# Attention scores of a pair of heads made together, the queries' low parts on halves of the array's rows

## The chip, the cores and the metric

The kernel runs on all 8 cores of one Trainium2 chip, without communication between them. The metric is the device time of the slowest core in microseconds (us). A trace is of one execution, on the slowest of its cores. A line number such as L833 is a line of the kernel before.

## What is computed

One inference step of a hybrid decoder layer: RMSNorm, one input projection into q, k, v (8 heads of 64) and u, vm (a gated spatial MLP), attention, merge, output projection, gated ConvFFN, per-layer embedding, final norm. The change is in the attention over the prompt of 2048 tokens, which is of the stick-breaking kind:

```python
def stick_breaking(q, k, v, sb_bias, q_pos, k_pos):
    z = jnp.einsum('bqhd,bkhd->bhqk', q.astype(jnp.float32), k.astype(jnp.float32)) * (HEAD_DIM_SB ** -0.5)
    z = z + sb_bias.astype(jnp.float32)[None, :, None, None]
    mask = k_pos[None, :] < q_pos[:, None]
    log_1mb = jnp.where(mask, jax.nn.log_sigmoid(-z), 0.0)
    suffix = lax.cumsum(log_1mb, axis=3, reverse=True) - log_1mb
    a = jnp.where(mask, jnp.exp(jax.nn.log_sigmoid(z) + suffix), 0.0)
    o = jnp.einsum('bhqk,bkhd->bqhd', a, v.astype(jnp.float32))
```

## The kernel before

Each core owns 256 tokens of the prompt as queries and goes through all 2048 as keys, in 8 tiles of 256, the own tile first. It projects keys and values of each tile itself, so the attention loop holds the projections of the next tile beside the scores of this one. A **unit** n is one head of one tile: 64 units, n = 8 j + head, with pair p = head // 2 and e = head % 2.

TensorE's program is one list in the order in which the loop writes it (L1063 to L1091). Step n holds, in this order: the scores of unit n, half of a head's share of the projection of tile j + 1 (24 matmuls of 256 columns for keys in heads 0 to 3, 12 of 512 for values in heads 4 to 7, both halves together), the turns of unit n - 2 (four transposes of the weights), the other half of the projection, at n below 4 a chunk of the MLP's mixing, what is due in banks 2 and 7 by a fixed table of steps (the tokens of the halo, the decode rows, the row norms: `BANK2`, `BANK7`, L292 to L301), and at even n the value sums of a pair (L894). In the last tile (n from 56) halves of the output projection (`mlp_half`) stand where the projections were.

Between scores and turns a unit goes through ScalarE (two sigmoids of the whole bank, L1331 and L1334), VectorE (a reverse scan for each of two query tiles, L1657) and GpSimd (the product, L596). ScalarE and VectorE copy the turned weights out of bank 3 in turn. Each of these engines runs its own list in the order of n.

All large products are made in fp32r from high and low parts: the high part is the value rounded to fp32r, the low part what is left. For the scores, `keys[b][:, p, e, :]` holds on the 64 rows of head e the high part of the keys and on the other 64 rows the low part of the same keys. `q_hi[:, p, e, :]` holds the high part of the queries of that head on both halves of the rows, `q_lo[:, p, e, :]` the low part on both halves. One matmul over 128 rows with `q_hi` thus gives high x high and high x low, one with `q_lo` low x high and low x low. For each unit and each of its two query tiles of 128 (i), `scores` (L823 to L839) issues these two, 256 columns wide, into the half i of bank n % 2; in the own tile (j = 0) a bf16 matmul adds the mask. Scores of unit n wait until unit n - 2 has been read out of the bank (`z_out`).

VectorE makes `q_lo` ahead of the loop (L1614 to L1617): for each head of the pairs two subtractions, one for each half of the rows. Then come two pairs of small copies (L1622, L1623) and the low parts of the VM weights (`low_in`, L1528), for which TensorE waits at the start of its VM chunks (L781 to L797). ScalarE writes `q_hi` at L1300.

The program has other instructions that use part of the array. `tile_position` gives the first row and column of the part; without it, it follows from the operands. The value sums use halves of the columns, the halo's scores (L904) quarters of the columns, `few_turns` at n = 37 a quarter of the rows (L946), and `root_row(0)` 8 rows with all 128 columns (L712 to L714) behind full ones (L707).

Of the kernel before, what the change touches and what calls it, by code (L numbers as in the profile page):

```python
# [7 lines left out]
F32R = mybir.dt.float32r  # L8
BF16 = mybir.dt.bfloat16
I32 = mybir.dt.int32  # L10
ALU = mybir.AluOpType
# [4 lines left out]
P = 128  # L16
BANK = 512
SEQ, DM, D_SB, D_MLP, D_FF, PLE = 2048, 1024, 512, 512, 2816, 256
HEADS, HD, PAIRS = 8, 64, 4
PAGES, PHYS = 16, 160  # L20
DEC = 4
OWN = SEQ // CORES
HALO, STATE = 2, 2
N = HALO + OWN + STATE + DEC
OWN0, DEC0 = HALO, HALO + OWN + STATE
KD = DM // P
TILE = 256
# [30 lines left out]
UNITS = HEADS * TILES  # L58
# [6 lines left out]
def f32(ap):  # L65
    return ap.bitcast(F32)


def build_program():
    nc = bass.Bass("TRN2", target_bir_lowering=False)  # L70
# [16 lines left out]
    columns = dram_in("columns", [P, P])  # L87
# [22 lines left out]
    def at(name, offset, shape, dt=F32):  # L110
        return nc.alloc_sbuf_tensor_at(name, list(shape), dt, offset=offset)
# [5 lines left out]
    KB = 4 * CHUNK  # L117
# [3 lines left out]
    r_q = region(4 * KB)  # L121
# [38 lines left out]
    ident_b = small("ident_b", [P, P], BF16)  # L160
    far_b = small("far_b", [P, TILE], BF16)
# [28 lines left out]
    q_all = at("q_all", r_m, [P, PAIRS, N])  # L190
# [4 lines left out]
    sq_mlp = at("sq_mlp", r_p + 2 * KB + 256, [P, PAIRS, N])  # L195

    q_hi = at("q_hi", r_q, [P, PAIRS, 2, TILE], F32R)
    q_lo = at("q_lo", r_q + 2 * KB, [P, PAIRS, 2, TILE], F32R)
    keys = [at(f"keys{b}", r_ks + 2 * b * KB, [P, PAIRS, 2, TILE], F32R) for b in range(2)]
    v = [at(f"v{b}", r_v + b * KB, [P, 2, BANK]) for b in range(2)]  # L200
    v_dec = at("v_dec", r_v + 2 * KB, [DEC, BANK])
# [42 lines left out]
    bank = [ctx.enter_context(nc.psum_tensor(f"bank{n}", [P, BANK], F32)) for n in range(8)]  # L244
    bank = [b[:, :] for b in bank]
# [4 lines left out]
    def sems(names):  # L250
# [15 lines left out]
    q_ready, q_used, q_out, q_hi_done, q_lo_done, u_ready, u_used, u_out, u_done, vm_ready, vm_used, vm_done = sems(  # L266
        "q_ready q_used q_out q_hi_done q_lo_done u_ready u_used u_out u_done vm_ready vm_used vm_done")
    ws_masked, mixed_ready, mixed_biased, om_done, mix_squared, mix_added, mix_summed, om_scaled = sems(
        "ws_masked mixed_ready mixed_biased om_done mix_squared mix_added mix_summed om_scaled")
    keys_hi, keys_lo, z_ready, rest_out, z_out, carry_set, scanned, weighed, carried = sems(  # L270
        "keys_hi keys_lo z_ready rest_out z_out carry_set scanned weighed carried")
# [134 lines left out]
    def unit(n):  # L406
        j, head = n // HEADS, n % HEADS
        return j, head // 2, head % 2

    with ctx, nc.Block() as block:  # L410
# [267 lines left out]
        def _(pe):  # L678
# [50 lines left out]
            for c in range(4):  # L729
                for kk in range(2):  # L730
# [3 lines left out]
                    for mt in range(4):  # L734
                        last = split(bank[mt][:, OWN0:N], *rows_of(K0 + c, kk, mt * P, mt * P + P), *x_of(0, k, OWN0, N), k == 0, k == KD - 1)
# [3 lines left out]
            for c in range(4):  # L739
# [3 lines left out]
                for kk in range(2):  # L743
                    k = 2 * c + kk
                    wait_w(V0 + c, kk)
                    for tt in range(2):
                        last = split(bank[5 + tt], *x_of(0, k, OWN0 + tt * P, OWN0 + (tt + 1) * P), *rows_of(V0 + c, kk), k == 0, k == KD - 1)
# [3 lines left out]
            for k in range(KD):  # L751
                last = decode_rows(bank[4], V0 + k // 2, k)
            last.then_inc(v_dec_ready, 1)

            for c in range(4):
                for kk in range(2):
                    k = 2 * c + kk
                    wait_w(Q0 + c, kk)
                    for mt in range(4):
                        if k == 0:  # L760
                            pe.wait_ge(k_out, mt + 1)
                        last = split(bank[mt][:, 0:N], *rows_of(Q0 + c, kk, mt * P, mt * P + P), *x_of(0, k, 0, N), k == 0, k == KD - 1)
# [18 lines left out]
            for c in range(4):  # L781
                for kk in range(2):
                    k = 2 * c + kk
                    wait_w(VM0 + c, kk)
                    for g, (t, a, b) in enumerate(((1, P, TILE), (0, OWN0, OWN0 + P), (0, OWN0 + P, OWN0 + OWN), (0, DEC0, N))):
# [4 lines left out]
                        if g == 3:  # L790
                            last = decode_rows(bank[g], VM0 + c, k)
# [29 lines left out]
                last.then_inc(mixed_ready if c % 2 else bank7_ready, 1)  # L821

            def scores(n):  # L823
                j, p, e = unit(n)
                z = bank[n % 2]
                if n == 0:
                    pe.wait_ge(q_lo_done, 4)
                    pe.wait_ge(far_made, 1)
                pe.wait_ge(*((vm_done, n + 1) if n < 2 else (z_out, n - 1)))
                pe.wait_ge(keys_lo, 4 * j + 2 * (p // 2) + e + 1)  # L830
                for i in range(2):
                    out, tokens, held = z[:, i * TILE:(i + 1) * TILE], slice(i * P, (i + 1) * P), keys[j % 2][:, p, e, :]
                    nc.tensor.matmul(out, q_hi[:, p, e, tokens], held, start=True, stop=False)  # L833
                    last = nc.tensor.matmul(out, q_lo[:, p, e, tokens], held, start=False, stop=j > 0)  # L834
                    if j == 0:

                        masked = slice(0, TILE) if i == 0 else slice(P, TILE)
                        last = nc.tensor.matmul(out[:, masked], ident_b[:, :], far_b[:, 0:TILE - i * P], start=False, stop=True)
                last.then_inc(z_ready, 1)  # L839

            def wait_bank_5_6(g):

# [219 lines left out]
            pe.wait_ge(ident_loaded, 16)  # L1062
            for n in range(UNITS + 3):  # L1063
                j, head = n // HEADS, n % HEADS
                if n < UNITS:
                    scores(n)
                if n < UNITS - HEADS:
                    project(j + 1, head, 0)
                elif n < UNITS:
                    mlp_half(head)  # L1070
                if 2 <= n < UNITS:
                    turns(n - 2)
                if n < UNITS - HEADS:
                    project(j + 1, head, 1)
                if n < 4:
                    mix_chunk(n)
                in_bank2(n)
                in_bank7(n)
                if n == UNITS:
                    turns(n - 2)  # L1080
                    sb_half(4, (0,))
                    sb_half(0, (0,))
                    sb_half(1, (0,))
                if n == UNITS + 1:
                    turns(n - 2)
                    sb_half(2, (0, 1))
                    for mt in (4, 0, 1):
                        sb_half(mt, (1,))
                    sb_half(3, (0, 1))
                if n >= 4 and n % 2 == 0:  # L1090
                    sums((n - 4) // 2)  # L1091
# [38 lines left out]
            for j in range(1, JF):  # L1130
                for side in range(2):
                    n = UP0 + 2 * j + side
# [390 lines left out]
        def _(dve):  # L1523
# [86 lines left out]
            for e in range(2):  # L1610
                rows = slice(HD * e, HD * e + HD)
                if e == 1:
                    low_in(U0 + 3)
                for half in range(2):  # L1614

                    dve.wait_ge(q_hi_done, 2 * e + 2)
                    nc.vector.tensor_tensor(q_lo[HD * half:HD * half + HD, :, e, :], q_all[rows, :, OWN0:OWN0 + OWN], f32(q_hi[rows, :, e, :]), ALU.subtract).then_inc(q_lo_done, 1)  # L1617
            dve.wait_ge(few_q_set, 1)
            dve.wait_ge(q_out, 4)
            for e in range(2):  # L1620
# [15 lines left out]
            def merge_chunk(c):  # L1636
                dve.wait_ge(*((mixed_ready, c // 2 + 1) if c % 2 else ready(f"mix{c}")))
                dve.wait_ge(mixer_loaded, 16 * 2)
                dve.wait_ge(q_lo_done, 4)
                dve.wait_ge(few_q_set, 3)  # L1640
                z = bank[4 if c % 2 else 7]
                before = BIASED[c] - (2 if c % 2 == 0 else 3)
                for a, b, first in ((0, OWN0 + P, 0), (OWN0 + P, OWN0 + OWN, HALO), (OWN0 + OWN, N, HALO + P)):
                    last_even = c % 2 == 0 and b == N
                    nc.vector.tensor_tensor(omT[:, c, a:b], z[:, a:b], bs[:, c, first:first + b - a], ALU.add).then_inc(bank7_out if last_even else mixed_biased, 1)
                dve.wait_ge(mixed_biased, BIASED[c])
                if c % 2 == 0:
                    dve.wait_ge(*left(f"mix{c}"))
                dve.wait_ge(u_done, c + 1)
                nc.vector.tensor_tensor(omT[:, c, :], omT[:, c, :], u[:, c, :], ALU.mult).then_inc(om_done, 1)  # L1650
# [412 lines left out]
```

## Time and profile before

| | us |
|---|---|
| median of 3 runs | 643.91 (643.07 to 644.11) |
| the profiled execution, its own time | 643.29 |
| span of its slowest core, core 1 | 641.7 |
| spans of the eight cores | 637.8 to 641.7 |
| attention loop, first scores to last value sums | 87 to 395 |

The span runs from the first instruction's start to the last one's end. The profile lists busy time by engine; PE is TensorE's matmuls and PEld its weight loads, which overlap them. A matmul's record lasts longer than the distance to the next one, because matmuls are pipelined; what it takes in a row of its kind is read from the starts. An fp32 matmul leaves two records, an fp32r one a single one. In a timeline row the columns are start, duration from the first to the last of the merged ones, engine, line, operation with tiles, rows*columns of the array, shape, and count; idle time ahead of it and what ended it stand in brackets.

### The profile page before, as it was taken

The numbers are of one execution on the slowest core, as the hardware profiler recorded it, in microseconds if no ns is written. First come the engines' busy times: TensorE is split into PE (matmuls) and PEld (weight loads), VectorE is DVE, ScalarE is ACT, GpSimd is POOL, SyncE is SP. The second block draws the span as 40 slices with busy tenths as digits, with TensorE's granted clock in tenths as the row PEclk, the third lists the DMA queues.
The fourth block names the chain that finished last, engine by engine and source line by source line (L and its number), as shares of the span: only waits on it lengthen the run. The fifth ranks groups of instructions, "written<-read, shape, count | busy, mean of one in ns | idle before, by whom it ended". The sixth has DMA issues, their size and how long they took to land.

```text
span 641.7 us, 14698 instructions; the slowest of 8 cores (637.8 to 641.7 us)
## 1 busy us (share of the span) xinstructions
PE 619.6 (97%) x4753; PEld 554.8 (86%) x4753; DVE 441.7 (69%) x707; ACT 365.7 (57%) x596; POOL 262.3 (41%) x422
## 2 busy tenths in 40 slices
PE   3999999999999999999999999999999999999995
PEld 3979688898887878879778888999999999999994
DVE  2569527747848678675857996789888778454564
ACT  3759255457465564655636775666555557444454
POOL 0021014466638578446833573435445443000011
PEclk9999999899999999999999999999999999999998
DMA  8965530042412516106133210876665556666401
GB/s 212 330 210 141 156 118 34 0 166 65 135 54 64 180 35 197 34 7 225 34 135 132 102 52 1 257 236 183 180 188 177 190 173 189 176 190 169 130 2 67
DMA packets 31353, 85.48 MB, mean 133 GB/s; under 512 B 3968, under 2 KB 12032, under 8 KB 31152
## 3 DMA queue, kind: packets, MB, share of 16 engines
q1 hardware_dynamic: 28720, 76.16, 38.2%
q0 software_dynamic: 2560, 8.39, 4.3%
q8 instruction: 41, 0.67, 0.4%
q14 instruction: 32, 0.26, 0.1%
HBM read 82.35 MB, written 2.18 MB: 132 GB/s over the span
## 4 chain that ended last, share of the span: by engine, by line
PE 83%; DVE 6%; issue 4%; DMA 3%; SPq 2%; ACT 1%; POOL 1%; DVEq 0%; ACTq 0%; POOLq 0%
PE bank L680 21%; PE bank L682 21%; PE bank L681 21%; PE bank L894 4%; PE bank L879 4%; PE bank L833 3%; DVE rest L1657 2%; DMA w_land<-weights 2%; PE bank L834 2%; SPq L416 1%; DVE keys L1568 1%; PE bank L918 1%; DMA s_land<-weights 1%; PE bank L929 1%; PE bank L958 1%
## 5 line engine op out<-in xcount | busy, mean ns | idle before, releaser
L596 POOL TENSOR_TENSOR beta<-beta,rest 128x512 f32<-128x512 f32 x64 | 78.1, 1221 | 114.7 <-DVE rest L1657 113.1
L1657 DVE TENSOR_TENSOR_SCAN rest<-rest 128x256 f32<-128x256 f32 x128 | 97.4, 801 | 36.3 <-ACT rest L1331 32.7
L680 PE MATMUL bank<-hn_hi,b_hi 128*128 128x262 f32 (+1 forms) x416 | 119.2, 287 | 0.0
L682 PE MATMUL bank<-hn_hi,b_lo 128*128 128x262 f32 (+1 forms) x416 | 118.0, 284 | 0.0
L681 PE MATMUL bank<-hn_lo,b_hi 128*128 128x262 f32 (+1 forms) x416 | 117.8, 283 | 0.0
L1534 DVE TENSOR_TENSOR b_lo<-b_land,b_hi 128x1024 fp32r<-128x1024 f32 x84 | 102.0, 1234 | 15.1 <-ACT b_hi L1227 15.1
L1331 ACT ACTIVATE rest<-bank,minus_bias 128x512 f32<-128x512 f32 x64 | 44.2, 690 | 78.9 <-PE bank L834 58.1
L680 PE MATMUL bank<-x_hi,w_hi 128*128 128x256 f32 (+1 forms) x256 | 76.0, 297 | 9.9 <-DVE w_lo L1528 9.9
L1227 ACT ACTIVATE b_hi<-b_land 128x1024 fp32r<-128x1024 f32 x84 | 84.0, 1049 | 0.0
L681 PEld LDWEIGHTS bank<-hn_lo,b_hi 128*128 128x128 f32 x416 | 78.5, 189 | 0.2
L680 PEld LDWEIGHTS bank<-hn_hi,b_hi 128*128 128x128 f32 x416 | 78.2, 188 | 0.4
L682 PEld LDWEIGHTS bank<-hn_hi,b_lo 128*128 128x128 f32 x416 | 78.1, 188 | 0.0
L682 PE MATMUL bank<-x_hi,w_lo 128*128 128x256 f32 (+1 forms) x256 | 73.1, 286 | 0.0
L681 PE MATMUL bank<-x_lo,w_hi 128*128 128x256 f32 (+1 forms) x256 | 73.1, 285 | 0.0
L680 PEld LDWEIGHTS bank<-x_hi,w_hi 128*128 128x128 f32 x256 | 49.5, 193 | 10.2 <-issue 10.2
L680 PE MATMUL bank<-w_hi,x_hi 128*128 128x512 f32 x128 | 53.5, 418 | 0.0
L661 POOL COPY last_rows<-temp 128x2 f32<-128x2 f32 x22 | 22.2, 1007 | 70.6 <-DVE temp L1852 70.6
L681 PE MATMUL bank<-w_lo,x_hi 128*128 128x512 f32 x128 | 50.7, 396 | 0.0
L682 PE MATMUL bank<-w_hi,x_lo 128*128 128x512 f32 x128 | 50.7, 396 | 0.0
L681 PE MATMUL bank<-f_lo,b_hi 128*128 128x262 f32 x176 | 50.0, 284 | 0.0
L680 PE MATMUL bank<-f_hi,b_hi 128*128 128x262 f32 x176 | 49.9, 283 | 0.0
L682 PE MATMUL bank<-f_hi,b_lo 128*128 128x262 f32 x176 | 49.8, 283 | 0.0
(288 smaller groups left out, 1564.9 us busy)
## 6 DMA issues: line engine op xcount, KB each, us to landing
b_land<-weights SPq DMA_DIRECT2D x84, 512.0 KB, 3.7
x_row<-x_rows SPq DMA_DIRECT2D x16, 512.0 KB, 7.0
x_land<-x_tiles SPq DMA_DIRECT2D x7, 1024.0 KB, 6.0
s_land<-weights SPq DMA_DIRECT2D x12, 512.0 KB, 8.4
w_land<-weights SPq DMA_DIRECT2D x7, 512.0 KB, 11.3
x_land<-x_own SPq DMA_DIRECT2D x4, 264.0 KB, 8.6
x_res<-x_own SPq DMA_DIRECT2D x1, 1056.0 KB, 6.1
y_out<-y_tok SPq DMA_DIRECT2D x4, 256.0 KB
```

The lines of the kernel that those rows point to most:

```text
L596: nc.gpsimd.tensor_tensor(beta[n % 3][:, :, :], beta[n % 3][:, :, :], rest[n % 3][:, :, 1:TILE + 1], ALU.mult).then_inc(weighed, 1)
L661: nc.gpsimd.tensor_copy(last_rows[:, j, 0, :], gate_t[j % 3][:, OWN0 + OWN - 2:OWN0 + OWN])
L680: nc.tensor.matmul(out, stat_hi, mov_hi, start=first, stop=False)
L681: nc.tensor.matmul(out, stat_hi, mov_lo, start=False, stop=False)
L682: return nc.tensor.matmul(out, stat_lo, mov_hi, start=False, stop=last)
L833: nc.tensor.matmul(out, q_hi[:, p, e, tokens], held, start=True, stop=False)
L879: last = nc.tensor.transpose(bank[3][:, kb * TILE + i * P:kb * TILE + (i + 1) * P], beta[n % 3][:, i, kb * P:(kb + 1) * P], ident[:, :])
L894: last = nc.tensor.matmul(bank[4][HD * e:HD * e + HD, 0:TILE], v[j % 2][:, kb, (2 * p + e) * HD:(2 * p + e + 1) * HD], aT[(2 * q + e) % 3] ...
L1227: nc.scalar.activation(split_of(n)[0][:, :], land_of(n)[:, :], ACT.Copy).then_inc(b_hi_done, 1)
L1331: nc.scalar.activation(rest[n % 3][:, :, 0:TILE], z, ACT.Sigmoid, bias=minus_bias[:, head:head + 1], scale=-1.0).then_inc(rest_out, 1)
L1534: nc.vector.tensor_tensor(lo[:, :], land_of(n)[:, :], f32(hi[:, :]), ALU.subtract).then_inc(b_lo_done, 1)
L1657: nc.vector.tensor_tensor_scan(back, back, back, rest[n % 3][:, i, TILE:TILE + 1], ALU.mult, ALU.min).then_inc(scanned, 1)
```

## The change

The scores of both heads of a pair are issued in one call, at even n, into banks 0 and 1. For each query tile the low parts come first: one matmul for each head over the 64 rows on which the keys' high part of that head lies, so that the two heads use the two halves of the array's rows. Then come the two full matmuls with `q_hi`, and the mask. The product low x low is no longer made. `q_lo` holds each head's low part once, on its own half of the rows, so VectorE makes two subtractions in place of four. The scores wait for both units of the pair before to have been read, and for the low keys of both heads.

```diff
-    q_lo = at("q_lo", r_q + 2 * KB, [P, PAIRS, 2, TILE], F32R)
+    q_lo = at("q_lo", r_q + 2 * KB, [P, PAIRS, TILE], F32R)
...
             def scores(n):
-                j, p, e = unit(n)
-                z = bank[n % 2]
+                j, p, _ = unit(n)
                 if n == 0:
-                    pe.wait_ge(q_lo_done, 4)
+                    pe.wait_ge(q_lo_done, 2)
                     pe.wait_ge(far_made, 1)
-                pe.wait_ge(*((vm_done, n + 1) if n < 2 else (z_out, n - 1)))
-                pe.wait_ge(keys_lo, 4 * j + 2 * (p // 2) + e + 1)
+                pe.wait_ge(*((vm_done, 2) if n == 0 else (z_out, n)))
+                pe.wait_ge(keys_lo, 4 * j + 2 * (p // 2) + 2)
                 for i in range(2):
-                    out, tokens, held = z[:, i * TILE:(i + 1) * TILE], slice(i * P, (i + 1) * P), keys[j % 2][:, p, e, :]
-                    nc.tensor.matmul(out, q_hi[:, p, e, tokens], held, start=True, stop=False)
-                    last = nc.tensor.matmul(out, q_lo[:, p, e, tokens], held, start=False, stop=j > 0)
-                    if j == 0:
-                        masked = slice(0, TILE) if i == 0 else slice(P, TILE)
-                        last = nc.tensor.matmul(out[:, masked], ident_b[:, :], far_b[:, 0:TILE - i * P], start=False, stop=True)
-                last.then_inc(z_ready, 1)
+                    columns, tokens = slice(i * TILE, (i + 1) * TILE), slice(i * P, (i + 1) * P)
+                    for e in range(2):
+                        rows = slice(HD * e, HD * e + HD)
+                        nc.tensor.matmul(bank[e][:, columns], q_lo[rows, p, tokens], keys[j % 2][rows, p, e, :], start=True, stop=False, tile_position=(HD * e, 0))
+                    for e in range(2):
+                        last = nc.tensor.matmul(bank[e][:, columns], q_hi[:, p, e, tokens], keys[j % 2][:, p, e, :], start=False, stop=j > 0)
+                        if j == 0:
+                            masked = columns if i == 0 else slice(TILE + P, 2 * TILE)
+                            last = nc.tensor.matmul(bank[e][:, masked], ident_b[:, :], far_b[:, 0:TILE - i * P], start=False, stop=True)
+                        if i == 1:
+                            last.then_inc(z_ready, 1)
...
-                if n < UNITS:
+                if n < UNITS and n % 2 == 0:
                     scores(n)
...
-                for half in range(2):
-                    dve.wait_ge(q_hi_done, 2 * e + 2)
-                    nc.vector.tensor_tensor(q_lo[HD * half:HD * half + HD, :, e, :], q_all[rows, :, OWN0:OWN0 + OWN], f32(q_hi[rows, :, e, :]), ALU.subtract).then_inc(q_lo_done, 1)
+                dve.wait_ge(q_hi_done, 2 * e + 2)
+                nc.vector.tensor_tensor(q_lo[rows, :, :], q_all[rows, :, OWN0:OWN0 + OWN], f32(q_hi[rows, :, e, :]), ALU.subtract).then_inc(q_lo_done, 1)
...
-                dve.wait_ge(q_lo_done, 4)
+                dve.wait_ge(q_lo_done, 2)
```

## Rows read from the trace of the kernel before

**Rows 1.** The page: busy time of TensorE, and the chain that ended last.

```profile
PE 619.6 (97%) x4753; PEld 554.8 (86%) x4753; DVE 441.7 (69%) x707; ACT 365.7 (57%) x596; POOL 262.3 (41%) x422
...
PE 83%; DVE 6%; issue 4%; DMA 3%; SPq 2%; ACT 1%; POOL 1%; DVEq 0%; ACTq 0%; POOLq 0%
```

**Rows 2.** Busy time by stretches: stretch and length, each engine, PEclk, DMA share, GB/s.

```profile
120.00:130.00 10.00, 10.00 (x71) 8.09 (x70) 6.48 (x13) 1.32 (x3) 3.43 (x7) 0.83 0.01 2
130.00:343.00 213.00, 211.76 (x1629) 174.94 (x1629) 144.59 (x227) 119.77 (x200) 130.94 (x204) 1.00 0.31 100
343.00:392.00 49.00, 47.68 (x353) 39.09 (x352) 45.46 (x67) 34.74 (x58) 28.96 (x38) 1.00 0.26 93
```

**Rows 3.** TensorE's waits: who waited for whom, us in total, times, longest.

```profile
PE bank L680 <- DVE s_lo L1528: 1.3, 1, 1.3
PE bank L879 <- DVE aT L1663: 1.0, 3, 0.5
PE bank L879 <- ACT aT L1340: 0.9, 1, 0.9
```

**Rows 4.** Timeline of TensorE: scores of unit 14 and the projection behind them.

```profile
158.38 0.28 PE L833 MATMUL bank<-keys,q_hi 128*128 128x256 f32 x1
...
158.85 0.40 PE L680 MATMUL bank<-w_hi,x_hi 128*128 128x512 f32 x1
...
159.55 0.39 PE L680 MATMUL bank<-w_hi,x_hi 128*128 128x512 f32 x1
```

**Rows 5.** Timeline of TensorE: a tile of 32 rows between full ones; one load.

```profile
274.34 0.39 PE L682 MATMUL bank<-w_hi,x_lo 128*128 128x512 f32 x1
274.66 0.19 PE L946 MATMUL bank<-ident_sb,few_b 32*4 32x32 f32 x1
274.77 0.39 PE L833 MATMUL bank<-keys,q_hi 128*128 128x256 f32 x1
275.00 0.28 PE L834 MATMUL bank<-keys,q_lo 128*128 128x256 f32 x1
...
274.88 0.19 PEld L834 LDWEIGHTS bank<-keys,q_lo 128*128 128x128 f32 x1
```

**Rows 6.** Timeline of TensorE: from 128 rows to 8, all columns kept.

```profile
34.07 0.28 PE L707 MATMUL bank<-ident_sb,rs_cols 128*128 128x128 f32 x1
34.27 0.18 PEld L712 LDWEIGHTS bank<-ident_sb,rs_cols 8*128 8x128 f32 x1
34.28 0.27 PE L712 MATMUL bank<-ident_sb,rs_cols 8*128 8x2 f32 x1
```

**Rows 7.** Timeline of TensorE: four column tiles with their loads; two full fp32 matmuls.

```profile
152.99 0.64 PE L904 MATMUL bank<-kT,qh 128*32 128x256 f32 x8
153.56 0.44 PE L894 MATMUL bank<-aT,v 128*64 128x256 f32 x2
...
152.99 0.16 PEld L904 LDWEIGHTS bank<-kT,qh 128*32 128x32 f32 x8 [0.36 <-issue]
...
397.86 0.61 PE L1097 MATMUL bank<-sq,mean 128*128 128x264 f32 x2
398.30 0.61 PE L1099 MATMUL bank<-sq,mean 128*128 128x264 f32 x2
```

**Rows 8.** Timeline in the last tile: the second sigmoid of unit 59, the scores of unit 60.

```profile
374.67 0.68 ACT L1334 ACTIVATE beta<-bank,consts_sb 128x512 f32<-128x512 f32 x1
...
375.58 0.36 PE L833 MATMUL bank<-keys,q_hi 128*128 128x256 f32 x1
```

**Rows 9.** Timeline ahead of the loop: the queries' parts, the VM split, TensorE behind it.

```profile
59.46 2.15 ACT L1300 ACTIVATE q_hi<-q_all 64x1024 fp32r<-64x1024 f32 x2
...
62.11 2.48 DVE L1617 TENSOR_TENSOR q_lo<-q_all,q_hi 64x1024 fp32r<-64x1024 f32 x2
...
65.17 1.42 DVE L1528 SCALAR_TENSOR_TENSOR s_lo<-s_land,cols,s_hi 128x512 fp32r<-128x512 f32 x2
...
66.38 0.47 PE L680 MATMUL bank<-s_hi,x_hi 128*128 128x512 f32 x1 [1.32 <-DVE s_lo L1528]
```

## The prediction, made before the change was run

> **What bounds the kernel now.** I read the page first. TensorE is busy 97% of the span, and the chain that ended last runs through it for 83% [rows 1]. The change touches the attention loop, 87 to 392 us, so I then read the busy time by stretches: TensorE has 211.8 of 213 us from 130 to 343, and 47.7 of 49 in the last tile, where VectorE with 45.5 is close behind [rows 2]. The list of TensorE's waits leaves little that is not its own: inside the loop 1.0 us in three waits for VectorE's copy of the turned weights and 0.9 us in one for ScalarE's, and ahead of the loop 1.3 us for the split of the VM weights [rows 3]. So whatever the scores take on TensorE goes into the end almost whole. The granted clock is 1.00, the upper of the two levels (2.4 GHz), but for a mean of 0.83 from 120 to 130 us [rows 2]; I forecast no change there.
>
> **What the scores cost now.** In the timeline one unit's four matmuls start at 158.38 and the next matmul at 158.85 [rows 4]: 0.1175 us each for 256 columns, back to back. Three 512-column matmuls, 158.85 to 159.55, give 0.233 each. A pair of heads takes eight, 0.94 us; there are 32 pairs.
>
> **What the change does to them.** Per pair and query tile (64 blocks in all) it replaces four full matmuls (0.47 us) by two half-row matmuls on the two halves of the array's rows, then two full ones. In columns streamed that saves one matmul if the halves run at once. But the array now goes from full rows to halves and back in each block: 128 new switches between tilings. The program before already has such switches, and I price them from it.
>
> *Drain.* At 274.34 a full 512-column matmul starts, at 274.66 a tile of 32 rows [rows 5]: 0.32 where 0.233 is due, so 0.087 are lost. Back: the tile starts at 274.66 and the full L833 at 274.77; 32 columns stream in 0.015, so 0.095 are lost. That tile is narrow in columns too; a switch of rows alone is L707 to L712, 128 rows to 8 with all 128 columns kept [rows 6]: 34.07 to 34.28 is 0.21, where full loads follow each other in 0.11 (L833's, which starts with it at 274.77, to the next at 274.88 [rows 5]), so 0.10. I take 0.09 a switch, bounds 0.087 and 0.10.
>
> *Load not ahead.* Within one tiling a load starts 0.12 before its matmul (274.88 against 275.00). After a switch the load starts with the matmul (34.27 and 34.28 [rows 6]), and the one behind it comes late: 274.77 to 275.00 is 0.23, where 0.1175 is due. I take 0.11, bounds 0.10 and 0.1125. The new half-row loads have 128 columns each, as L712's has, so both directions pay.
>
> The Trainium skill, TensorEngine Tiling (Array Packing), section Tiling Modes, says that a change of the tiling mode, unlike one of the tile, drains TensorE; the trace agrees, with the 0.09 above. By the drain alone the sum would be 645.1, worked out below among the rivals; the rows show the load on top.
>
> *The two halves.* No two row halves run together in this trace. The nearest are four column tiles, L904: eight passes of 256 columns from 152.99 to 153.56, 0.57 with a drain, where one full-width matmul of 264 columns (two passes) takes 0.44, 397.86 to 398.30 [rows 7]; four in a row would be 1.76. Their eight loads lie within 0.16, so tiles load and stream side by side. I take the halves as parallel, 0.1175 for both; the other end is one after the other, 0.11 more (a load behind a load).
>
> One block: 0.09 + 0.11 + 0.1175 + 0.09 + 0.11 + 2 x 0.1175 = 0.7525, against 0.47: +0.2825, times 64 = **+18.1 us**. In five blocks the instruction ahead is already tiled (two mix chunks, few_z1, few_turn_new, few_sum1) and its drain is paid today: -0.5. The mask's bf16 matmuls keep their number and place behind a full matmul: 0.
>
> **The moved step.** Scores of odd units go one step ahead and take two waits with them. For the keys both low halves are wanted, which VectorE wrote at least four steps earlier: 0. For the banks, PE now waits at an even step until the unit just before has been read from both; behind that wait stand the projections, the turns and so all of PE. Today the closest is in the last tile: ScalarE's second sigmoid starts at 374.67, takes 0.68, and the scores of unit 60 start at 375.58 [rows 8], 0.23 to spare. As the odd unit's scores are now a step old by then, ScalarE can be done sooner: 0, bound +1.2 (four pairs of the last tile by 0.3). Scores of unit 0 wait for a second GELU: 0, bound +0.7, one activation. The even unit's scores are ready about 0.9 later in its step (the second block of 0.75, and part of the first), hidden by the step between scores and turn. No DMA is issued or moved, and no wait of SP's or POOL's queue changes.
>
> **VectorE ahead of the loop.** Two of four subtractions for the low queries go, 1.24 each (62.11, two in 2.48 [rows 9]). Behind them the copies and the VM split start at 65.17, and PE has waited 1.32 for it at 66.38. Afterwards: queries' high parts end at 61.61, one subtraction to 62.9, copies (0.55) to 63.45, first half of the split (0.71) to 64.2, and 0.5 later, as today, PE may go: 64.7, before the 65.06 at which it falls idle. **-1.3**, bound 0. What is late next is nothing: the next VM weights are wanted a chunk, some 5 us, later.
>
> **Waits that a slower PE absorbs.** The three of 1.0 us vanish when each step is 0.28 longer: **-1.0**. The 0.9 us is one turn behind another at the tail, and stays; bound -0.9.
>
> Sum: 18.1 - 0.5 - 1.3 - 1.0 = **+15.3**. The profiled execution took 643.29 us (span 641.7 and 1.6 around it), so 658.6; the median of the runs is 0.6 above it: **659.2 us**, +2.4%.
>
> **The rivals.** *Halves one after the other* (0.18): the second load waits for the first, as full loads do 0.11 apart [rows 5]. 64 x 0.11 = +7.0: 666.2. For it: no row halves overlap in the trace; against: L904's tiles do.
>
> *Switches free, so faster* (0.08): going to halves of the rows is no switch to the array, and loads run ahead. Then 64 x (0.1175 - 0.235) = -7.5, and -1.3 ahead of the loop, with no waits to absorb: 635.1. Its place is the 128 switches, and it decides below 0.059 a switch, half of the matmul saved; the rows show 0.2. For it: no pair of 64-row tiles is in the trace; against: L712 changes rows alone and pays. The Trainium skill, same page, section Overview, gives up to 2x for a contraction of 64 or less; taken alone it is this case.
>
> *One of the two prices only* (0.06): drain without load, 64 x (0.18 + 0.1175 - 0.235) = +4.0, less 2.8: 645.1; load without drain, 64 x 0.1025 = +6.6, less 2.3: 648.2. Against: rows 5 and 6 show both together.
>
> *Other* (0.02): a new wait for the banks, or the clock at its lower level (1.2 GHz) again, as from 120 to 130, where the mean of 0.83 cost about 1.7 us.
>
> **How the numbers follow.** My case has 0.66. Its own bounds: blocks 16.4 to 19.7, credits 0.5 to 3.7, stalls 0 to 1.9, so 656.6 to 665.0. The range 654 to 669 takes that, and the rival above up to most of its spread; left out are the free switches, the single prices and some of the tails, about 0.2. A measurement tells 0.2%, 1.3 us, from no change. Faster 0.08 (switches free), same 0.03 (drain alone), slower 0.89.
>
> **What would show it.** In the profile after: the low matmuls of two heads starting together (else the first rival); about 0.32 between a 512-column matmul and the first low one, and loads of low and first high matmuls starting with them; a block near 0.75 us; TensorE's 1.3 us wait ahead of the loop gone; waits for VectorE's copies gone; no wait ahead of the low matmuls. Free switches, or loads that start ahead of the drain, would make the forecast wrong, and so would a PE that waits in the loop for something else.

## The result and the profile after

The changed kernel takes **657.04 us** (median), the kernel before, run beside it on the same chip, 644.01: a ratio of **1.0203**, 95% interval [1.0189, 1.0217]. Slower by 2.0%. Ratios, here and below, leave out the runs in a slower state of the chip (one of these six, 691.24 us); medians in us are of all runs. The profiled execution took 656.77 us (span 655.2, core 6), 13.5 more than the one before (643.29); the forecast for that difference was 15.3.

The page after, busy time of TensorE and the chain that ended last, which answer to [rows 1]:

```profile
PE 636.3 (97%) x4753; PEld 554.6 (85%) x4753; DVE 436.1 (67%) x705; ACT 363.3 (55%) x596; POOL 254.3 (39%) x422
...
PE 96%; DMA 2%; DVE 1%; issue 0%; SPq 0%; ACT 0%; DVEq 0%; ACTq 0%
```

The reader is to see that TensorE holds as many instructions as before (4753) and 16.7 us more busy time, and that the chain now goes through it for 96% of the span, not 83%. VectorE's 6% and the 4% of issue in the old chain have shrunk to 1% and nothing. The list of TensorE's waits (who waited for whom, us in total, times, longest), answering to [rows 3]:

```profile
PE bank L681 <- DVE w_lo L1533: 10.5, 2, 8.3
PE bank L1202 <- DVE sq L1928: 1.4, 1, 1.4
PE bank L884 <- ACT aT L1345: 0.9, 1, 0.9
PE bank L934 <- issue: 0.5, 1, 0.5
```

The wait for the VM weights' split and the three for VectorE's copies of the turned weights are gone, and no line of the scores (L836 low, L838 high) is in the list. The first two rows lie outside the attention loop. By stretches (length, each engine, granted clock, DMA share, GB/s), answering to [rows 2]:

```profile
120.00:130.00 10.00, 10.00 (x70) 7.95 (x69) 6.20 (x10) 1.84 (x4) 3.45 (x6) 0.83 0.01 2
130.00:347.00 217.00, 216.46 (x1564) 168.09 (x1563) 139.75 (x222) 112.77 (x192) 124.52 (x200) 1.00 0.30 98
347.00:405.00 58.00, 57.11 (x422) 44.77 (x421) 48.18 (x75) 39.59 (x67) 28.74 (x41) 1.00 0.22 79
```

TensorE now leaves 0.54 us of 217 free in the body of the loop, against 1.24 of 213. The granted clock is as before, with the same 0.83 from 120 to 130 us. The third stretches don't hold the same work, so the 48.2 of 58 for VectorE can't be set against the 45.5 of 49 before. From the first scores of the last tile to the last value sums it is busy 29.4 of 33.8 us before and 26.9 of 34.8 after: it has more room there than it had.

One pair of heads in the timeline of TensorE (start, length, line, operation, number merged), answering to [rows 4]; then the loads of the same stretch:

```profile
160.65 0.40 PE L683 MATMUL bank<-w_hi,x_lo 128*128 128x512 f32 x1
160.97 0.38 PE L836 MATMUL bank<-keys,q_lo 64*128 64x256 f32 x2
161.28 0.50 PE L838 MATMUL bank<-keys,q_hi 128*128 128x256 f32 x2
161.72 0.38 PE L836 MATMUL bank<-keys,q_lo 64*128 64x256 f32 x2
162.03 0.51 PE L838 MATMUL bank<-keys,q_hi 128*128 128x256 f32 x2
162.37 0.40 PE L681 MATMUL bank<-w_hi,x_hi 128*128 128x512 f32 x1
```

```profile
160.97 0.18 PEld L836 LDWEIGHTS bank<-keys,q_lo 64*128 64x128 f32 x2 [0.37 <-issue]
161.28 0.30 PEld L838 LDWEIGHTS bank<-keys,q_hi 128*128 128x128 f32 x2
161.72 0.19 PEld L836 LDWEIGHTS bank<-keys,q_lo 64*128 64x128 f32 x2
162.03 0.30 PEld L838 LDWEIGHTS bank<-keys,q_hi 128*128 128x128 f32 x2
162.26 0.19 PEld L681 LDWEIGHTS bank<-w_hi,x_hi 128*128 128x128 f32 x1
```

Two low matmuls together last 0.38, as long as a single one (0.38, experiment 5), and in all 64 blocks of all eight cores the second starts 3 or 4 ns behind the first: the halves do run side by side. A block starts every 0.75 us (160.97 to 161.72). From the 512-column matmul to the first low one 0.32 go by, where 0.233 is due; from the low pair to the high one 0.31; and the loads of L836 and L838 start with their matmuls (160.97, 161.28), not 0.11 ahead of them as that of L681 does (162.26 against 162.37).

VectorE ahead of the loop, answering to [rows 9]: one subtraction per head (L1621) instead of two, and the split of the VM weights (L1533) that TensorE used to wait for starts 1.4 us earlier, at 63.76 rather than 65.17.

```profile
61.95 1.22 DVE L1621 TENSOR_TENSOR q_lo<-q_all,q_hi 64x1024 fp32r<-64x1024 f32 x1 [1.00 <-ACT q_hi L1305]
...
63.76 1.42 DVE L1533 SCALAR_TENSOR_TENSOR s_lo<-s_land,cols,s_hi 128x512 fp32r<-128x512 f32 x2
```

**Where the 13.5 us are.** Medians over the 8 cores of the profiled executions, in us:

| stage | before | after | difference |
|---|---|---|---|
| start to the first scores | 85.28 | 84.71 | -0.6 |
| first scores to the end of the last sums | 308.73 | 322.54 | +13.8 |
| from there to the end | 245.73 | 246.01 | +0.3 |

Inside the loop I take core 0, whose granted clock is 1.00 from 120 to 130 us in the trace after and whose loop is among the shortest of both: 307.61 before, 320.97 after, +13.36. Summed from the start of each TensorE instruction to the start of the next, by the operands:

| core 0, start to next start, us | before | after | difference |
|---|---|---|---|
| the 256 matmuls on the keys | 36.30 | 45.30 | +9.0 |
| what stands ahead of a block and now drains: the projections' w_hi,x_lo; halo transposes; mask; turns, few_b, dec_rows | 54.68 | 58.14 | +3.5 |
| projections, and the output projection's mlp_hi, now first behind the sums (w_hi,x_hi; x_hi,w_hi; mlp_hi,b_hi) | 61.79 | 64.63 | +2.8 |
| what stands ahead of turns that used to wait for VectorE's copies (x_hi,w_lo; mlp_hi,b_lo) | 34.01 | 32.23 | -1.8 |

These four rows make +13.5; all the others together are -0.15. The 64 new blocks take 45.30 + 3.46 = 48.8 us, 0.76 each, where 0.7525 was forecast. So it is not the new blocks that were cheaper than forecast: it is the old scores that were dearer. At the 0.1175 of [rows 4] 256 matmuls would be 30.1 us; they took 36.3. In the trace before, core 1, twice (timeline of TensorE, behind the sums and behind the halo transposes):

```profile
154.58 0.38 PE L833 MATMUL bank<-keys,q_hi 128*128 128x256 f32 x1
154.80 0.28 PE L834 MATMUL bank<-keys,q_lo 128*128 128x256 f32 x1
...
176.31 0.36 PE L833 MATMUL bank<-keys,q_hi 128*128 128x256 f32 x1
176.51 0.28 PE L834 MATMUL bank<-keys,q_lo 128*128 128x256 f32 x1
```

The first matmul took 0.22 and 0.20 to the next, not 0.1175: the old scores already stood behind transposes and tiled work, and paid the late load for it. On core 0, 30 units behind the sums lost 3.16 us that way and 26 others behind the mask, transposes and tiles 2.34. The low ones lost 0.69, of which 0.52 lie in two places of the last tile: there the first matmul of the output projection starts 0.376 behind the scores, where in the changed kernel it is 0.12 each time. What it waited for was not followed. The 3.16 did not go away; in the new order a projection is first behind the sums and pays it, 157.54 to 157.88, 0.34 instead of 0.233 (timeline after):

```profile
157.01 0.60 PE L899 MATMUL bank<-aT,v 128*64 128x256 f32 x4
157.54 0.50 PE L681 MATMUL bank<-w_hi,x_hi 128*128 128x512 f32 x1
157.88 0.39 PE L682 MATMUL bank<-w_lo,x_hi 128*128 128x512 f32 x1
```

The 2.34 were a cost that the old scores already paid in their places. The sum charged the new blocks for it and, but for the 0.5, did not take it off the old ones.

### The profile page after: what moved, and what is told of

Same layout as the page of the kernel before. It is cut to its first block, busy times and chain, and to the rows that moved or that the text cites. A ratio compares the mean times of both kernels' runs of the same rounds, so it can differ in the third digit from the quotient of the medians.

```text
span 655.2 us, 14630 instructions; the slowest of 8 cores (651.4 to 655.2 us)
## 1 busy us (share of the span) xinstructions
PE 636.3 (97%) x4753; PEld 554.6 (85%) x4753; DVE 436.1 (67%) x705; ACT 363.3 (55%) x596; POOL 254.3 (39%) x422
## 4 chain that ended last, share of the span: by engine, by line
PE 96%; DMA 2%; DVE 1%; issue 0%; SPq 0%; ACT 0%; DVEq 0%; ACTq 0%
PE bank L681 25%; PE bank L683 24%; PE bank L682 24%; PE bank L899 5%; PE bank L884 4%; PE bank L838 4%; PE bank L836 3%; DMA w_land<-weights 2%; PE bank L923 1%; PE bank L909 1%; PE bank L934 1%; PE bank L963 1%; PE bank L724 1%; PE bank L1117 1%; PE bank L708 1%; PE bank L726 0%
## 5 line engine op out<-in xcount | busy, mean ns | idle before, releaser
L1661 DVE TENSOR_TENSOR_SCAN rest<-rest 128x256 f32<-128x256 f32 x128 | 92.0, 760 | 43.4 <-ACT rest L1336 40.5
L681 PE MATMUL bank<-hn_hi,b_hi 128*128 128x262 f32 (+1 forms) x416 | 119.2, 287 | 0.0
L1539 DVE TENSOR_TENSOR b_lo<-b_land,b_hi 128x1024 fp32r<-128x1024 f32 x84 | 101.9, 1233 | 15.2 <-ACT b_hi L1232 15.1
L681 PE MATMUL bank<-x_hi,w_hi 128*128 128x256 f32 (+1 forms) x256 | 77.8, 304 | 10.5 <-DVE w_lo L1533 10.5
L681 PEld LDWEIGHTS bank<-hn_hi,b_hi 128*128 128x128 f32 x416 | 78.3, 188 | 0.4
L681 PEld LDWEIGHTS bank<-x_hi,w_hi 128*128 128x128 f32 x256 | 50.0, 195 | 15.3 <-issue 15.3
L681 PE MATMUL bank<-w_hi,x_hi 128*128 128x512 f32 x128 | 55.0, 430 | 0.0
L682 PEld LDWEIGHTS bank<-x_lo,w_hi 128*128 128x128 f32 x256 | 50.1, 196 | 0.0
L681 PE MATMUL bank<-f_hi,b_hi 128*128 128x262 f32 x176 | 49.9, 283 | 0.0
L683 PEld LDWEIGHTS bank<-x_hi,w_lo 128*128 128x128 f32 x256 | 49.8, 195 | 0.0
```

Source lines behind the costliest of these rows:

```text
L681: nc.tensor.matmul(out, stat_hi, mov_hi, start=first, stop=False)
L682: nc.tensor.matmul(out, stat_hi, mov_lo, start=False, stop=False)
L683: return nc.tensor.matmul(out, stat_lo, mov_hi, start=False, stop=last)
L1539: nc.vector.tensor_tensor(lo[:, :], land_of(n)[:, :], f32(hi[:, :]), ALU.subtract).then_inc(b_lo_done, 1)
L1661: nc.vector.tensor_tensor_scan(back, back, back, rest[n % 3][:, i, TILE:TILE + 1], ALU.mult, ALU.min).then_inc(scanned, 1)
```

## The experiments

Ten kernels. They test whether each change between full rows and halves costs TensorE about 0.2 us, and whether the halves run side by side. Rivals: the halves run one after the other; the cost lies in the new order of the pairs, or in the subtractions' place. In the shortened edits `low(i, e)` and `high(i, e)` stand for the low and the high matmul of query tile i and head e; edits are cut to the lines that matter.

**1. Two switches a pair instead of four.** The low matmuls of both query tiles first, then the four high ones.

```
-for i in range(2):
-    for e in range(2): low(i, e)
-    for e in range(2): high(i, e)
+for i, e in ((0, 0), (0, 1), (1, 0), (1, 1)): low(i, e)
+for e in range(2): high(0, e); high(1, e)
```

> Only the order within a pair is changed against the changed kernel: the low matmuls of both query tiles come first, then the high ones, so a pair has 2 switches between half rows and full rows instead of 4. Theory of the switches (each costs a drain of 0.09 and a load of 0.11 that is not ahead): 2 x 0.2 us less in each of 32 pairs, -12.8, so about 644.2 us, no different from the kernel before by more than 1. Rival, that the cost is in making both heads together a step earlier and waiting for both banks: nothing changes, about 657. Rival, drain without load: -5.8, about 651.

Measured: 644.47 us, ratio 1.0003 [0.999, 1.0015]. 64 of the 128 switches less are worth 657.04 - 644.47 = 12.6 us, **0.197 each**. Four low matmuls, two by two, then four high ones (timeline of this kernel):

```profile
244.03 0.39 PE L683 MATMUL bank<-w_hi,x_lo 128*128 128x512 f32 x1
244.35 0.50 PE L834 MATMUL bank<-keys,q_lo 64*128 64x256 f32 x4
244.78 0.74 PE L838 MATMUL bank<-keys,q_hi 128*128 128x256 f32 x4
245.36 0.28 PE L681 MATMUL bank<-x_hi,w_hi 128*128 128x256 f32 x1
```

Entry 0.32 as in the changed kernel, so 0.09 of drain; four low matmuls 0.43, late load and drain included; four high ones 0.58, late load included. That is 1.10 a pair where eight clean full matmuls are due 0.94: with two switches for each pair the half rows cost more than they save. By how much depends on what full rows pay in the same places, and experiment 4 says it.

**2. The pairing alone.** Both heads' scores together, low parts on full rows, four subtractions as in the kernel before.

```
-nc.tensor.matmul(bank[e][:, columns], q_lo[rows, p, tokens], keys[j % 2][rows, p, e, :], ..., tile_position=(HD * e, 0))
+nc.tensor.matmul(bank[e][:, columns], q_hi[:, p, e, tokens], keys[j % 2][:, p, e, :], start=True, stop=False)
+nc.tensor.matmul(bank[e][:, columns], q_lo[:, p, e, tokens], keys[j % 2][:, p, e, :], start=False, stop=j > 0)
```

> Both heads made together at even steps with the waits of the changed kernel, but low and high matmuls on full rows and four subtractions, as in the kernel before: the moved step alone, no half rows. Theory of the switches: the moved step costs nothing, 643 to 644.5 us. Rival, that the wait for both banks or the later first half costs: 650 to 657.

Measured: 642.44 us, ratio 0.9974 [0.9962, 0.9985]. A gain of 0.3%, and a little more than expected. Its waits inside the loop, after the copies' three waits of [rows 3]:

```profile
PE bank L882 <- ACT aT L1343: 0.9, 1, 0.9
PE bank L932 <- issue: 0.5, 1, 0.5
PE bank L681 <- issue: 0.2, 1, 0.2
```

The waits for VectorE's copies vanish with the pairing alone (on four of the eight cores one of 0.2 us is left), while TensorE's own work is not longer. So it was not the slower TensorE that absorbed them.

**3. The two subtractions alone.** The kernel before, its unpaired order and full rows kept; the other half of the low queries is zeros written by GpSimd, so the product of the two low parts is left out, as in the change.

```
-for half in range(2):
-    nc.vector.tensor_tensor(q_lo[HD * half:HD * half + HD, :, e, :], ...)
+nc.vector.tensor_tensor(q_lo[rows, :, e, :], ...)
+step(nc.gpsimd.memset(f32(q_lo[HD - HD * e:2 * HD - HD * e, :, e, :]), 0.0))
```

> The kernel before with one part of the change alone: two subtractions for the low queries in place of four, the other half of the rows zeroed by GpSimd while it has nothing else to do, so that low x low is left out and all matmuls stay on full rows, head by head. Theory: TensorE's wait ahead of the loop goes, 0.8 to 1.3 us less than the kernel before, 642.6 to 643.1. Rival, that the wait is for something else (the landing of the weights): no change, 643.9.

Measured: 643.34 us, ratio 0.9992 [0.9982, 1.0002]: about -0.5 us, not clear of no change. The wait for the VM split is gone, those for the copies remain (1.1 us, three times).

**4. Both without half rows.** Pairs and two subtractions, full rows: the change less its half rows.

```
 # experiment 2, and
+step(nc.gpsimd.memset(f32(q_lo[HD - HD * e:2 * HD - HD * e, :, e, :]), 0.0))
```

> Both heads made together on full rows (the run with full rows, 642.4 us), and two subtractions instead of four: everything of the change but the half rows. Theory: the two gains add, 642.4 - 1.0 = 641.4 us, and the half rows alone cost the distance to the changed kernel, 657.0 - 641.4 = 15.6.

Measured: 641.79 us, ratio **0.9972** [0.996, 0.9983]. This beats both kernels, by 0.3% and 2.3%, and it prices the half rows of the change by themselves: 657.0 - 641.8 = 15.2 us, 0.24 a block, about the 15.3 of core 0 above (9.0 + 3.5 + 2.8). By the operands it is 12.2 on the keys (33.1 on core 1 of this kernel, against 45.3) and 3.5 on what stands ahead of the blocks: here too the late loads behind the sums have moved from the scores to the projections, so the 2.8 stands on both sides. Against it, experiment 1 loses 644.47 - 641.79 = 2.7 us. From experiment 2 it can't be told apart: their intervals overlap.

**5. Twice the switches.** Low, high, low, high: never two halves at once.

```
+for i in range(2):
+    for e in range(2): low(i, e); high(i, e)
```

> Against the changed kernel the order in each block is low and high of the first head, then low and high of the second: 4 switches in a block instead of 2, and the two low matmuls no longer run side by side. Theory of the switches: 64 x (2 x 0.2 + 0.1175) = +33, about 690 us. Drain without load: 64 x (0.18 + 0.1175) = +19, about 676. If switches were not the cause: +7.5 for the lost side by side alone, about 664.5.

Measured: 692.23 us, ratio 1.0747 [1.0719, 1.0775]. The timeline of one pair:

```profile
246.51 0.38 PE L834 MATMUL bank<-keys,q_lo 64*128 64x256 f32 x1
246.82 0.38 PE L838 MATMUL bank<-keys,q_hi 128*128 128x256 f32 x1
247.13 0.38 PE L834 MATMUL bank<-keys,q_lo 64*128 64x256 f32 x1
247.45 0.39 PE L838 MATMUL bank<-keys,q_hi 128*128 128x256 f32 x1
247.76 0.38 PE L834 MATMUL bank<-keys,q_lo 64*128 64x256 f32 x1
```

Every matmul, low or high, takes 0.31 to the next where 0.1175 is due: 0.195 a switch, the same in both directions. On core 1, matmuls on keys and mask took 32.0 us more than in the changed kernel; 64 x 0.1175 = 7.5 of that is the halves no longer side by side, and the other 24.5 over 128 more switches is 0.191. The other 3.1 us of this core's loop fit a lower granted clock. Its means of 0.85, 0.98 and 0.94 in the stretches below are 1.5, 0.4 and 1.2 us lost, an estimate from these rows; core 1 of the changed kernel has 1.00 in all three (core 1 of this kernel, columns as above):

```profile
120.00:130.00 10.00, 10.00 (x70) 8.24 (x69) 5.62 (x9) 2.06 (x4) 3.16 (x5) 0.85 0.01 2
...
340.00:360.00 20.00, 20.00 (x102) 13.12 (x101) 13.00 (x19) 6.77 (x12) 6.87 (x15) 0.98 0.27 87
360.00:380.00 20.00, 20.00 (x156) 17.26 (x154) 9.64 (x18) 8.23 (x15) 7.18 (x13) 0.94 0.06 23
```

**6. Are the halves really parallel?** The low matmuls in the order head 0, head 0, head 1, head 1, so that neighbours share a half.

```
-for i, e in ((0, 0), (0, 1), (1, 0), (1, 1)): low(i, e)
+for i, e in ((0, 0), (1, 0), (0, 1), (1, 1)): low(i, e)
```

> Like the order with all low matmuls first, but the four low ones go first head, first head, second head, second head: only the middle two can run side by side, so a pair streams three low matmuls in a row instead of two. If the halves run side by side: 32 x 0.1175 = +3.8 against the run with all low first, about 648. If they do not: no difference between the two.

Measured: 644.90 us, ratio 1.0001 [0.9987, 1.0014]: the expected loss did not come. Its timeline:

```profile
246.94 0.39 PE L683 MATMUL bank<-w_hi,x_lo 128*128 128x512 f32 x1
247.26 0.51 PE L834 MATMUL bank<-keys,q_lo 64*128 64x256 f32 x4
247.70 0.75 PE L838 MATMUL bank<-keys,q_hi 128*128 128x256 f32 x4
```

The four low matmuls again take 0.44 to the first high one, as in experiment 1 (0.43). Their recorded starts lie two by two, 247.262 and 247.269, 247.485 and 247.491. Four one behind the other would need 0.35 for the starts alone, and in the program's order, if two of one half can't overlap, only the second and the third could run together, which makes three rounds. So matmuls run side by side here too, and the experiment did not separate what it was meant to: I had taken for granted that TensorE starts them in the program's order and that two on the same half follow each other. Which of the two fails stays open. That the halves are parallel rests on the timelines and on experiments 1 and 5.

**7, 8. The scores directly behind the sums.** There TensorE is in column tiles already, so I hoped to save a switch. Seven is experiment 1 with the scores of pair n + 1 at the odd step n (from the fourth pair on), eight the same on full rows with two subtractions.

```
-if n < UNITS and n % 2 == 0: scores(n)
+if n in (0, 2, 4): scores(n)
+if n % 2 == 1 and 5 <= n < UNITS - 1: scores(n + 1)
```

> The order with all low matmuls first (644.5 us), and from the fourth pair on the scores of a pair are issued half a pair earlier, right behind the value sums, which use halves of the columns: the array goes from the sums' tiling to the half rows directly, one switch less in 29 pairs. Theory of the switches: 29 x 0.2 = -5.8, so 638.7 us, if ScalarE has read both banks by then; each pair for which it has not adds up to 1 us, which a wait ahead of the low matmuls would show. If going from halves of columns to halves of rows costs as much as by way of full ones: 644.5.

> The same place behind the sums, but on full rows and with two subtractions: the control for the place alone. Theory of the switches: the sums' own switch back stays, so no gain from the place, 641.4 us as with both heads together on full rows; more if ScalarE has not read the banks. If the place itself gains (units earlier, fewer waits): below 641.

Measured: 656.81 us, ratio 1.0196 [1.0181, 1.0211], and for the control a ratio of 1.0208 [1.019, 1.0226]. Both expected numbers were missed: the condition named with them, that ScalarE has read both banks by then, did not hold. The waits of the first of the two inside the loop:

```profile
PE bank L834 <- ACT beta L1345: 10.8, 9, 2.1
PE bank L888 <- DVE aT L1673: 0.8, 1, 0.8
PE bank L834 <- DVE keys L1579: 0.7, 1, 0.7
```

The second bank of the pair is still being read by ScalarE when the scores want it, and TensorE stands, with the projections queued behind it. That is the wait for banks that the prediction put at nothing for the change itself, and rightly: a step later it is not there.

**9, 10. The same with ScalarE earlier.** Both sigmoids of a pair at the even step, ahead of ScalarE's other work; nine on half rows, ten on full rows.

```
-if n < UNITS: sigmoids(n)
+if n < UNITS and (n < 6 or n % 2 == 0): sigmoids(n)
+if 6 <= n < UNITS and n % 2 == 0: sigmoids(n + 1)
```

> The kernel with the scores of a pair issued directly behind the sums of the pair before (low matmuls first, two switches between full and half rows a pair), with one thing more: from unit 6 on ScalarE makes the sigmoids of both units of a pair one behind the other at the even step, ahead of its other work, instead of one at each step. If TensorE's wait there came only from beta being read late (10.8 us of waits on ScalarE in the trace before this change, and the rest of the loss behind them), the banks are free when the scores come and the entry of the half rows has the drain of the sums' own end only: 638.7 us, that is 0.992 of the first kernel. If the place behind the sums is itself too early for the banks (the second beta needs the turns of the unit three before, and TensorE makes these late), the waits stay and the time is 648 to 657. Its control tells whether ScalarE's order alone costs time.

> The control: the same place of the scores and the same order of ScalarE, with low parts on full rows and two subtractions (no half rows anywhere). If the banks are free in time, 641.4 us as with the scores in their old place; if not, the same waits as its twin, 650 to 660. The difference of the two is the price of half rows in this place: about -2.7 us if low matmuls side by side with two switches a pair are worth it there, 0 if a wait covers both.

Measured: ratios 1.0029 [1.0016, 1.0042] and 1.0043 [1.0027, 1.006]. Most of the 11 us come back, so the wait on ScalarE was their cause, but what was hoped for does not come. The waits of nine inside the loop, core 5, and how it enters the half rows there:

```profile
PE bank L888 <- DVE aT L1675: 1.5, 3, 0.9
PE bank L834 <- ACT beta L1345: 1.2, 1, 1.2
PE bank L888 <- ACT aT L1351: 0.9, 1, 0.9
```

```profile
196.97 1.08 PE L903 MATMUL bank<-aT,v 128*64 128x256 f32 x8
197.99 0.50 PE L834 MATMUL bank<-keys,q_lo 64*128 64x256 f32 x4
198.42 0.74 PE L838 MATMUL bank<-keys,q_hi 128*128 128x256 f32 x4
199.00 0.39 PE L681 MATMUL bank<-w_hi,x_hi 128*128 128x512 f32 x1
```

The last pair of sums starts at 197.67, 0.216 behind the pair ahead of it, and 0.316 later come the low matmuls, so 0.10 is lost: from a tile of columns to a tile of rows TensorE pays about as much as from full rows. Experiment 9 took 3.9 us more than experiment 4. Its waits for banks and copies (the first two rows) are 2.7 us on this core, the fastest, and 3.2 and 4.4 on the two slowest; of these experiment 4 has at most one of 0.2 us, for a copy. Between nine and ten the intervals overlap, so whether half rows gain anything in this place stays open; the -2.7 expected is not shown.

## Why the prediction came out as it did

**What bounds the kernel** held: what TensorE took longer went into the end, and no new wait stands in its list.

**The price of a block** held in each part: 0.32 into the halves, loads that start with their matmul, the two halves in the time of one, 0.76 a block against 0.7525. A switch is 0.197 and 0.195 by experiments 1 and 5, where 0.09 + 0.11 had been put together from [rows 5, 6]. The rivals fall with it: the halves one after the other (experiments 1 and 5, and the timeline), free switches, and one of the two prices alone. The drain and the late load were told apart by the rows only; no run removed one of them, so their shares of the 0.2 are argued, and the sum is shown. The Trainium skill, TensorEngine Tiling (Array Packing), section Tiling Modes, has the drain; these traces agree (0.09 from 160.65 to 160.97), and show about as much again for the load that then starts with its matmul.

**The step that failed** is the "-0.5" for "five blocks" behind tiled work, together with the 0.47 that each old unit was charged. One clean unit [rows 4] was taken for all. In [rows 5] itself L833 needs 274.77 to 275.00, a late load in an old score; I used it to price the new ones and didn't subtract it from the old. Counted over core 0, 26 old first matmuls lost 2.34 that the change doesn't add, and two late starts in the last tile lost 0.52 that it removes. The blocks are thus worth +15.3 in the loop (9.0 + 3.5 + 2.8), not 17.6.

**The VM wait**, -1.3, was mis-sized too: 1.3 is the wait of core 1, the slowest before. On the eight cores it is 0.8 to 1.3, median 0.9, and after the change it is gone on all. Over the cores the scores start 0.6 earlier, by medians of starts that lie 2 to 3 us apart. Experiments 3 (-0.5) and 4 against 2 (-0.65) point the same way, but neither is clear of no change.

**The three waits for VectorE's copies** did go, and core 0 gained 1.8 rather than 1.0 there. The list counts idle time from the end of a record, 0.28 after its start, though the next matmul could have started 0.12 after it; by the starts, four turns on core 0 came 0.25 to 0.67 late, 1.8 together. But the reason given, a slower TensorE, is wrong: experiment 2 removes them without it. I put it down to the pairing, which gives the odd unit's scores, and with them its sigmoids, a step earlier; that link was not tried alone.

Together: blocks 15.3, waits -1.8, other rows of the loop -0.15, so +13.4 on core 0 (+13.8 by medians), -0.6 ahead of it, +0.3 behind: 13.5 against 15.3. The sign was never in question, and the time lies inside the range. How close the total came is in part luck: the blocks came out 2.3 lower and the copies' waits gave 0.8 more than forecast, against 0.7 less from the VM wait and 0.3 lost behind the loop.

## What to carry to other kernels

Count the changes of tiling, not the columns saved: here a switch of row tiling costs as much as some 430 columns (0.2 us against 0.1175 for 256), so work on halves has to save more than its two switches in each run. With four low matmuls in a run it still lost 2.7 us to full rows. By the numbers here, two switches of 0.197 against 0.1175 saved by each pair of low matmuls, it would take four pairs, eight low matmuls, in a run; that is an estimate, and no run had more than two pairs. The Trainium skill, TensorEngine Tiling (Array Packing), section Overview, speaks of up to 2x for short contractions; the low matmuls did stream in half the time, and the kernel was 2% slower. When pricing a replacement, sum the old operation over all its places, first instances too: what it already pays (here late loads behind transposes and tiles, 2.3 us) is not added by the change. And try the free by-products of a change alone: the pairing and the two subtractions without half rows took 0.9972 of the kernel before, and the pairing alone, 0.9974, can't be told from it.

## What was not expected of the hardware

Low matmuls given in the order head 0, head 0, head 1, head 1 started two by two, mostly 6 or 7 ns apart (3 or 4 in the changed kernel), and cost no more than in alternating order (experiment 6). The records don't tell which of the four is which.

The stretch of granted clock 0.83 from 120 to 130 us comes on some cores and not on others of the same execution: core 0 of the changed kernel has 1.00 there, core 6 0.83, and their loops are 320.97 and 322.76 us. In experiment 5 a second such stretch stood at 360 to 380 us (mean 0.94); what sets it off was not followed.
